# Hybrid streaming encoder on eight cores: four first value tiles over half of x each, one sample step moved, scales turned as transposes

**Profile.** How to read it: one execution, slowest core, us unless ns; L and a number is a source line. 1 busy time by engine, 2 the same in 40 slices (tenths; PEclk the granted TensorE clock), 3 DMA queues, 4 the chain that set the end, 5 groups by cost and what they waited for, 6 DMA issues and landing times.

```text
span 418.7 us, 8225 instructions; the slowest of 8 cores (413.4 to 418.7 us)
## 1 busy us (share of the span) xinstructions
PE 405.2 (97%) x3423; PEld 381.6 (91%) x3423; DVE 163.4 (39%) x352; ACT 130.9 (31%) x286; POOL 54.0 (13%) x75
## 2 busy tenths in 40 slices
PE   9999799989999999999999999999999999999994
PEld 8999697888989898899987879999999999999993
DVE  2757356464663376576224464521111100000043
ACT  3746353744442054253125544231111100000022
POOL 0004173020152000110273000000000000000032
PEclk9999999999999999999999999999999999999996
DMA  6995984740005401004051399888889738788601
GB/s 176 284 313 170 275 258 147 179 143 0 16 0 153 143 36 39 16 1 152 14 170 64 99 314 355 241 262 270 265 265 290 260 119 286 253 260 290 208 2 57
DMA packets 25941, 71.61 MB, mean 171 GB/s; under 512 B 3664, under 2 KB 9912, under 8 KB 25904
## 3 DMA queue, kind: packets, MB, share of 16 engines
q1 hardware_dynamic: 22544, 64.57, 48.9%
q0 software_dynamic: 2976, 6.22, 5.2%
q10 hardware_dynamic: 384, 0.29, 0.2%
HBM read 69.43 MB, written 3.32 MB: 174 GB/s over the span
## 4 chain that ended last, share of the span: by engine, by line
PE 84%; DMA 5%; DVE 4%; ACT 3%; issue 2%; SPq 0%; POOLq 0%; DVEq 0%; ACTq 0%
PE scores L1741 34%; PE projected L1166 10%; PE projected L1168 9%; PE projected L1167 9%; PE projected L1248 3%; PE turned L1370 3%; PE projected L1389 3%; DMA keys_turned<-x_turned 3%; DMA weight_ring<-w_q 2%; PE scores L1779 2%; PE scores L1346 2%; PE projected L1425 2%; DVE row_max_negated L1024 1%; ACT work L785 1%; PE projected L1413 1%
## 5 line engine op out<-in xcount | busy, mean ns | idle before, releaser
L1741 PE MATMUL scores<-h_times_gain,weight_ring 128*128 128x144 f32 x512 | 63.0, 286 | 0.0
L1741 PE MATMUL scores<-hidden,weight_ring 128*128 128x144 f32 x512 | 62.9, 286 | 0.0
L1741 PEld LDWEIGHTS scores<-h_times_gain,weight_ring 128*128 128x128 f32 x512 | 62.9, 190 | 0.0
L1741 PEld LDWEIGHTS scores<-hidden,weight_ring 128*128 128x128 f32 x512 | 62.8, 190 | 0.0
L1166 PE MATMUL projected<-w_values_hi,x_hi 128*128 128x256 f32 (+2 forms) x208 | 60.0, 288 | 1.9 <-ACT values L750 1.6
L1167 PE MATMUL projected<-w_values_lo,x_hi 128*128 128x256 f32 (+2 forms) x208 | 58.4, 281 | 0.0
L1168 PE MATMUL projected<-w_values_hi,x_lo 128*128 128x256 f32 (+2 forms) x208 | 58.4, 281 | 0.0
L1166 PE MATMUL projected<-x_hi,w_keys_hi 128*128 128x260 f32 x192 | 55.6, 290 | 0.1
L1168 PE MATMUL projected<-x_hi,w_keys_lo 128*128 128x260 f32 x192 | 54.1, 282 | 0.0
L1167 PE MATMUL projected<-x_lo,w_keys_hi 128*128 128x260 f32 x192 | 54.1, 282 | 0.0
L1166 PEld LDWEIGHTS projected<-w_values_hi,x_hi 128*128 128x128 f32 x208 | 39.2, 188 | 5.8 <-ACT values L750 3.3
(11 more groups left out here) (274 smaller groups left out, 582.4 us busy)
## 6 DMA issues: line engine op xcount, KB each, us to landing
weight_ring<-w_up SPq DMA_DIRECT2D x32, 512.0 KB, 5.6
weight_ring<-w_down SPq DMA_DIRECT2D x32, 512.0 KB, 6.2
weight_ring<-w_v SPq DMA_DIRECT2D x8, 512.0 KB, 5.5
work<-x_rows SPq DMA_DIRECT2D x8, 512.0 KB, 10.6
weight_ring<-w_q SPq DMA_DIRECT2D x8, 512.0 KB, 7.3
weight_ring<-w_out SPq DMA_DIRECT2D x8, 512.0 KB, 12.0
weight_ring<-w_ple_gate SPq DMA_DIRECT2D x8, 512.0 KB, 7.5
weight_ring<-w_k SPq DMA_DIRECT2D x6, 512.0 KB, 6.7
```

The source lines that it names most:

```text
L1741: last = nc.tensor.matmul(product_bank(step), w[:, (k % KD) * P:(k % KD) * P + P], operand[:, k, :], start=k == 0, stop=k == blocks - 1)
```

**Starting point.**

| what | value |
|---|---|
| time, median of 3 runs | 418.38 us (417.96 to 419.41) |
| the profiled execution's own time | 420.55 us |
| its span, slowest core (core 0) | 418.7 us |
| spans of the other cores | 413.4 to 417.0 us |
| TensorE busy | 405.2 us (97%) |
| VectorE, ScalarE, GpSimd busy | 163.4, 130.9, 54.0 us |
| chain that ended last | TensorE 84%, DMA 5%, VectorE 4%, ScalarE 3%, issue 2% |
| DMA | 71.61 MB, mean 171 GB/s |

**Task.**

```
def _layer(h, p_l, past, ...):                 # D_MODEL 1024, HEAD_DIM 64, 4 heads per group
    xn = _rmsnorm(h, g_attn)
    aq, ak, av, bq, bk, bv, cq, ck, cv, dq, dk, dv, dlogf = _project(xn, w_in, b_f)
    # past: cached keys and values are put ahead of the sample's own
    a_out = _stick_breaking(aq, a_k, a_v, q_pos, k_pos)
    b_out = ...                                # sliding window with sinks
    c_out = _rmsnorm(_diff_attention(cq, c_k, c_v, ...), diff_gain) * (1.0 - lam_init)
    d_out = _forgetting_attention(dq, d_k, d_v, ...)
    h = h + concatenate([a_out, b_out, c_out, d_out]) @ w_out
    h = h + square(relu(_rmsnorm(h, g_mlp) @ w_up)) @ w_down
    h = h + sigmoid(h @ w_ple_gate) * (p_l @ w_ple_proj)

def reference(...):
    # x_prompt (1, 1024, 1024) without a cache, x_sample (8, 16, 1024) with 256 cached positions
    y_prompt, y_sample = _rmsnorm(hp, g_final), _rmsnorm(hs, g_final)
    # also returned: the new keys and values of each group, and the log gates
```

**Change tried.** The first two half chunks of x are queued ahead of the second weight tile, and the first four value tiles of A all take their first half of x before the second half; tiles 2 and 3 get banks of their own (those later used for turning). The counts of `x_lo` follow the new order. The warm-up products after the bias table are 12 instead of 16. Row block 5 of x is queued after the two query tiles of A. The sample values of C (`("VS", "C")`) stand before the attention steps of their tick, and the key split of C stands two value tiles later; steps of A's sample softmax move by a tick. The two places that turn a column of scales use `transpose` instead of `matmul` with the identity.

```diff
-            out.append((t + (1 if g == "A" else 0.5) + late, 2, ("X2", g, y)))
+            out.append((t + ((2 if u == SAMPLE else 1) if g == "A" else 0.5) + late, 2, ("X2", g, y)))
             if g == "A":
-                out.append((t + 2 + late, 3, ("X3", g, y)))
+                out.append((t + (3 if u == SAMPLE else 2) + late, 6 if y % 2 else 3, ("X3", g, y)))
...
-            out = [("TAB",), ("W", "v", g, 0), ("XS", 0, 0), ("W", "v", g, 1), ("XS", 0, 1), v[0], v[1], ("W", "k", g, 0), ("E", 0), ("E", 1)]
-            out += [("XS", 1, 0), k[0][0], ("XS", 1, 1), v[2], v[3], ("E", 2), ("E", 3), ("XS", 2, 0), k[0][1], ("XS", 2, 1)]
+            out = [("TAB",), ("W", "v", g, 0), ("XS", 0, 0), ("XS", 1, 0), ("W", "v", g, 1), ("XS", 0, 1), ("XS", 1, 1), v[0], v[1], v[2], v[3], ("W", "k", g, 0)]
+            out += [("E", 0), ("E", 1), ("E", 2), ("E", 3), ("XS", 2, 0), k[0][0], ("XS", 2, 1), k[0][1]]
...
-        v = [v[8], v[0], v[1], ("VS", g), ("W", "k", g, 0)] + v[2:8]
+        v = [v[8], v[0], v[1], ("VS", g)] + v[2:4] + [("W", "k", g, 0)] + v[4:8] if g == "C" else [v[8], v[0], v[1], ("VS", g), ("W", "k", g, 0)] + v[2:8]
...
-                if items and items[0] == ("VS", "B"):
+                if items and items[0] in (("VS", "B"), ("VS", "C")):
...
-                return M[PROJ[step] % 2]
+                return TB[step[2] - 2] if step in (("V", "A", 2), ("V", "A", 3)) else M[PROJ[step] % 2]
...
-                        last = nc.tensor.matmul(out, rcol[0:rows, t:t + 1].broadcast_to((rows, P)), ident[0:rows, 0:rows], start=True, stop=True)
+                        last = nc.tensor.transpose(out, rcol[0:rows, t:t + 1].broadcast_to((rows, P)), ident[0:rows, 0:rows])
...
-                def first_values(t0):
-                    c = t0 // 2
+                def first_values():
                     for half in range(2):
-                        for t in range(t0, t0 + 2):
-                            if half == 0:
+                        for t in range(4):
+                            if half == 0 and t < 2:
                                 bank_free(("V", "A", t))
                             cols = slice(t * P, t * P + P)
                             for k in range(4 * half, 4 * half + 4):
-                                pe.wait_ge(x_lo, KD * c + k + 1)
+                                pe.wait_ge(x_lo, 8 * half + 4 * (t // 2) + k % 4 + 1)
...
-                        keep_clock(16)
+                        keep_clock(12)
...
                         if n == 0:
                             x_chunk(0, (0, 4))
+                            x_chunk(1, (0, 4))
                         elif n == 1:
                             x_chunk(0, (4, KD))
+                            x_chunk(1, (4, KD))
                         elif n == 2:
-                            x_chunk(1, (0, 4))
-                            x_chunk(1, (4, KD))
...
-                            for t in (4, 6, 5):
+                            for t in (4, 6):
                                 x_rows(t)
                         elif n == 5:
-                            for t in (7, 8):
+                            for t in (5, 7, 8):
                                 x_rows(t)
...
-                            nc.tensor.matmul(out[:, 0:P], r[:, 1, 0:1].broadcast_to((P, P)), ident, start=True, stop=True)
-                            nc.tensor.matmul(out[:, P:OWN], r[:, 1, 1:2].broadcast_to((P, P)), ident[:, P - DEC_S:], start=True, stop=True, skip_group_check=True).then_inc(res_turned, 1)
+                            nc.tensor.transpose(out[:, DEC_S:OWN], r[:, 1, 1:2].broadcast_to((P, P)), ident)
+                            nc.tensor.transpose(out[:, 0:P], r[:, 1, 0:1].broadcast_to((P, P)), ident).then_inc(res_turned, 1)
```

More of the change, by code:

```diff
@@ L860, in x_low @@
                     for k in range(4 * half, 4 * half + 4):
-                        dve.wait_ge(x_hi, KD * c + k + 1)
+                        dve.wait_ge(x_hi, 8 * half + 4 * c + k % 4 + 1 if c < 2 else KD * c + k + 1)
                         nc.vector.scalar_tensor_tensor(xl[:, k, cols], xc[c][:, k, :], gains[:, G_ATTN + k:G_ATTN + k + 1], xh[:, k, cols],
@@ L1156, in turn_rstd @@
                     pe.wait_ge(n_col, 1)
+                    evacuated(pe, ("V", "A", 2))
+                    evacuated(pe, ("V", "A", 3))
                     pe.wait_ge(const_in, 64)
@@ L1235, in keys @@
                         pe.wait_ge(w_split, split_of("k", g, j))
-                    pe.wait_ge(x_lo, KD * (n + 1) if g == "A" and j == 0 else KD * 4)
+                    pe.wait_ge(x_lo, KD * max(n + 1, 2) if g == "A" and j == 0 else KD * 4)
                     out = bank(step)[:, 0:hi - lo]
@@ L1437, in pe_steps @@
                     elif kind == "V" and step[1] == "A" and step[2] < 4:
-                        if step[2] % 2 == 0:
-                            first_values(step[2])
+                        if step[2] == 0:
+                            first_values()
                     elif kind == "V" and step[2] == 8:
@@ L1543, in x_chunk @@
                         if c == 3:
-                            sp.wait_ge(x_lo, KD)
+                            sp.wait_ge(x_lo, KD + 4)
                         sp.dma_start(xc[c][:, k, :], i["x_turned"].rearrange("p (k n) -> p k n", k=KD)[:, k, cols]).then_inc(x_rest[c] if k.start else x_in[c], 16)
```

**Estimate beforehand.** The prediction took TensorE, busy for 97% of the span, to bound the kernel. Its terms, 0.2 + 1.8 + 1.0 + 1.2 + 0.3 = 4.5 us, of which it kept 4.0, gave 414.4 us, range 411.8 to 417.8.

**Outcome.** Faster: a run takes 1.3% less time than it did.

The changed kernel took 412.86 us (median of 4 runs, 412.75 to 413.42) against 418.21 us before (now also a median of 4): a ratio of 0.9869 with a 95% interval of 0.9848 to 0.9890, some 5.4 us faster. In the profiled execution the spans of the eight cores are 408.7 to 411.5 us, with core 0 again the slowest. In the profile before, core 0 was an outlier at 418.7 us with a median of 415.3 us over the cores; after, the median is 410.4 us.

A forecast was written before the change was run, and what follows sets the result against it.

The forecast's parts named there:

- The start: First four value tiles of A: TensorE waited for x_lo only 0.2 us, so their new order wins 0.2 us.
- The density: A's value products from 14.38 us to the sample parts: nearly without a gap, 0.109 us a product.
- The query tile: TensorE's 2.6 us wait for the first query tile: row block 5 leaving the queue ahead of it takes 1.8 us off.
- the way to a slower end: Late second weight tile, half chunks and row block 5: TensorE waits some 3 us twice, gains halve, 422 us; slower: chance 0.10.
- The sample values of C: Placed before a chain of ScalarE, they remove most of the wait on values, 1.3 us in its longest: 1.0 us.
- The turns: Turning the scales drops one of two passes of nine products, about 1.2 us; the turn at the end saves about 0.3 us.

**Why the prediction was right in sum, and wrong in several of its steps.**

The time was forecast as 414.4 us, range 411.8 to 417.8, from 4.0 to 4.5 us of gains; it came out at 412.86 us, 5.4 us faster than before. The main cause of that is a sum of waits and passes taken off TensorE, which is busy for 97% of the span and sets the end. The largest part that shows on every core is the moved steps of C's projection and of A's softmax: with them alone the kernel took 0.9937 of the time before (2.6 us less), and TensorE's way from C's sample parts to D's shortened by 1.57 + 0.92 us on all eight cores. The new order of x, of the first tiles and of row block 5 alone gave 0.9923 (3.2 us less on the slowest core, some 2.1 us on the median core), the two turns alone 0.9955 (1.9 us). No single one is the cause, and the single gains add up to more than the whole: 7.7 against 5.5 us, at intervals of about 1 us each. By the span of the median core over all runs they come nearer, 2.08 + 2.50 + 1.45 = 6.0 against some 5.6 us, and part of what is lacking is a wait that only the whole change brings (0.6 us on the median core, under the query tile below).

That the sum came near is in part luck. On the median core the start gave 0.9 us where 0.2 were counted, the query tile 0.7 instead of 1.8, the sample values 1.6 instead of 1.0, and the turns 1.1 and 0.4 instead of 1.2 and 0.3; 0.9 us had no term, and 0.6 us were given back. The errors went both ways.

- **The start (wrong).** The prediction took 14.38 us for the first value product, found a wait of only 0.2 us for x_lo on core 0 and concluded that TensorE finds little to win there, 0.2 us. But at 14.38 us the chain enters TensorE; that is not its first product. The trace before has that product at 11.1 us (core 0, line, count, ns, first and last start):

```profile
L1166 PE MATMUL projected<-w_values_hi,x_hi x56: 274/280/382, 11.1 to 39.9; 128*128 128x256 f32 x56
```

  After the 24 products of two tiles over the first half of x, TensorE then waited for the second half, which ScalarE began to split at 13.29 us on this core. The wait of 0.2 us is core 0's; over the eight cores of that execution it was 0 to 1.5 us, the longest on core 7:

```profile
PE projected L1166 <- DVE x_lo L862: 1.5, 1, 1.5
```

  Four tiles over the first half fill that time, and within the stretch the profile shows no such wait on any core: from the first product to the sample parts 28.82 us instead of 29.74, a gain of 0.9 us on the median core. Before, the cores lay between 28.9 and 30.6 us, after between 28.6 and 29.3 us.

- **The density (wrong).** 26.07 us were divided by ten steps of 24 products to get 0.109 us a product. By 14.38 us the 24 products were done already, and 26.07 / 216 = 0.121 us; the 240 products of the changed kernel take 28.82 / 240 = 0.120 us. From 14.38 us on the stretch is without gaps, but at that pace, so the figure could not show the wait ahead of it.

- **The query tile (right on the core that was read, too large for the others, and its reason holds in part).** 1.8 us were taken off because row block 5 leaves the queue ahead of the tile. On core 0 the stretch from the sample parts to the first query fell from 10.31 to 7.53 us, and the query products after it, which ran at half clock for a part of their time before, from 5.77 to 4.08 us. On the median core the stretch fell by 0.7 us. From its issue the tile took 6.9 us to land before, 5.4 us in the changed kernel and 6.2 us with row block 5 alone put back to its early place (medians of the cores, one execution each), where TensorE has other work for some 6.3 us. So row block 5 explains some 0.8 us of the landing; the rest stays open. The kernel with row block 5 put back took 412.5 us, not more; what the late place saves at the query tile it gives back when the scales come late, at the first scores of A (waits of 0.5 to 1.1 us on five cores, 0.6 us more to C's first query on the median core). The prediction had named that the late block can hold VectorE ahead of the queries' evacuation as the way to a slower end. It happened, but smaller: TensorE waited 0.5 us for that evacuation on core 0 and at most 1.1 us for keys, where the prediction had some 3 us twice.

- **The sample values of C (right, too small).** 1.0 us was counted from the longest wait of 1.3 us. With the sample values placed ahead of the attention steps and the key split two tiles later, and nothing else, the stretch from C's sample parts to its first query shortened by 1.57 us, and the waits on values fell from 1.7 to 0.4 us; the two were not separated. The bank was held by four ScalarE passes of about 1.05 us; they now come after the evacuation. The Trainium skill, "PSUM — Partial Sum Buffer", section "Engine vs sequencer instructions", states that the queues of ScalarE, VectorE and GpSimd are strictly first in, first out. The trace agrees: the 0.45 us evacuation, whose products had ended by 80.5 us, starts only at 84.40 us, after the last of the four passes.

- **The sample softmax a tick later (missed).** It was in the diff and had no term. VectorE's scan of 2.31 us stood ahead of the key split and the queries' evacuation, for which TensorE waited 0.8 us on every core; moved, it gave 0.92 us on every core, and the same scan then took 1.11 us; why it became shorter, the runs do not show. The wait stood among TensorE's waits in the trace before and was passed over (core 0):

```profile
PE projected L1389 <- DVE queries_turned L942: 0.8, 1, 0.8
```

- **The turns (right in the mechanism, the size in part by luck).** 1.2 us were forecast, 1.07 us were measured (2.26 to 1.19 us), and 0.4 us at the end where 0.3 us were. The price of 5.77 / 32 = 0.18 us a product came from query products of which a part ran at half clock, and nine of them would make 1.6 us, not 1.2. At full clock they took 4.08 / 32 = 0.13 us, which for eight products of 128 columns and a short one of 16 gives about 1.0 us. The Trainium skill, "TensorE: Matmul & The Clock Gate", section "Part 4: PE-mode transpose", describes a transpose as a matmul in a mode of its own, with the identity as the other operand. The trace agrees: a block is one matmul record of some 0.27 us. As a plain matmul with the identity it was two records of that length.

**What to carry to other kernels.**

When an engine is busy for 97% and still waits, take its waits row by row, on several cores, and ask for each what stands ahead of the releasing instruction in that engine's own order; a short evacuation behind a chain of long passes is worth moving, whichever engine the chain is on. Here a wait that is the same on all cores gave its full size and a little more when removed (1.3 us on values gave 1.57, 0.8 us on queries 0.92); one that depends on a transfer's landing (the query tile) differs from core to core, and a reordered queue can give back at the next consumer what it saved at the first. The entry of the chain into an engine is not that engine's first instruction: look up the first start of the group.

**What the runs showed of the hardware that was not expected.**

A stop of 2.6 us cost TensorE half of its clock for most of the following 4 us on one core, and a stop of the same length cost another core nothing. On core 0 of the kernel before, TensorE stood some 2.6 us; the windows around it (us, TensorE and weight load busy, VectorE, ScalarE, GpSimd, granted clock, DMA share, GB/s):

```profile
48.00:50.00 2.00, 0.07 (x1) 0.00 (x0) 1.19 (x2) 1.04 (x1) 0.66 (x1) 1.00 0.94 287
50.00:52.00 2.00, 1.31 (x5) 1.34 (x6) 0.47 (x1) 0.00 (x0) 0.00 (x0) 0.64 1.02 314
52.00:54.00 2.00, 2.00 (x10) 2.00 (x10) 0.00 (x0) 0.43 (x1) 0.60 (x1) 0.51 0.88 312
54.00:56.00 2.00, 2.00 (x18) 2.00 (x18) 1.43 (x2) 0.72 (x2) 1.99 (x3) 1.00 0.36 115
```

The clock fell to half, the lower of its two levels, and came back by 54 us; the 32 query records took 5.77 us instead of 4.08. Core 1 of the same execution stood 2.7 us at the same place and kept its clock:

```profile
48.00:50.00 2.00, 0.66 (x6) 0.45 (x4) 0.60 (x2) 1.04 (x1) 0.04 (x1) 1.00 1.12 352
50.00:52.00 2.00, 0.69 (x5) 0.72 (x6) 1.05 (x1) 0.00 (x0) 0.00 (x0) 1.00 0.85 262
```

With the two turns changed and nothing else it was core 6 that fell, after a wait of 1.9 us for the same tile, and its queries took 5.83 us. So a late tile costs one core more than its wait, 1.7 us here, and since the time is that of the slowest core it weighs more there than in the median. What decides which core loses the clock, the runs do not show.
